# Later transposes, other PSUM banks and a new order of splits at the start of each MLP layer

**Profile.** One profiled execution on the slowest core, in us unless ns is written; L12 is line 12 of the kernel. 1 busy time (PEld: TensorE's weight loads), 2 busy tenths in 40 slices (PEclk: granted clock), 3 DMA queues, 4 the chain that ended last, 5 costly groups with the idle time before them and its releaser, 6 DMA issues. The chain is left out here.

```text
span 1347.3 us, 19355 instructions
## 1 busy us (share of the span) xinstructions
PE 1320.1 (98%) x7550; PEld 1149.8 (85%) x7550; DVE 826.6 (61%) x1061; ACT 658.7 (49%) x902; POOL 165.2 (12%) x203
## 2 busy tenths in 40 slices
PE   8999999998999999999999999999999899999997
PEld 5788888898898998978888888888889889898996
DVE  5466445477959587694344344344457785958677
ACT  5555444367556564663333313313326746557463
POOL 2121000021111222110000000000011211112220
PEclk9999999999999999999999999999999899999999
DMA  7321221568898989863222232232246889898983
GB/s 249 100 63 55 79 81 52 187 121 211 217 225 200 226 178 231 216 175 129 79 78 78 66 106 78 78 99 80 86 140 134 195 220 223 212 232 165 221 221 100
DMA packets 94206, 198.42 MB, mean 147 GB/s; under 512 B 8744, under 2 KB 25384, under 8 KB 94000
## 3 DMA queue, kind: packets, MB, share of 16 engines
q1 hardware_dynamic: 74160, 124.44, 28.2%
q0 software_dynamic: 19968, 72.90, 27.9%
HBM read 128.09 MB, written 2.11 MB: 97 GB/s over the span
## 5 line engine op out<-in xcount | busy, mean ns | idle before, releaser
L698 PE MATMUL bank<-h_ops,w 128*128 128x256 f32 x2688 | 329.0, 285 | 9.7 <-issue 9.5
L698 PEld LDWEIGHTS bank<-h_ops,w 128*128 128x128 f32 x2688 | 327.7, 194 | 11.1 <-issue 10.3
L1500 DVE TENSOR_TENSOR w<-raw_tiles,w 128x1024 fp32r<-128x1024 f32 x224 | 265.8, 1223 | 81.8 <-ACT w L1144 81.8
L723 PE MATMUL bank<-w,arena_q 128*128 128x512 f32 x1344 | 309.8, 391 | 0.0
L723 PEld LDWEIGHTS bank<-w,arena_q 128*128 128x128 f32 x1344 | 250.4, 188 | 56.1 <-DVE x L1714 5.0
L1144 ACT ACTIVATE w<-raw_tiles 128x1024 fp32r<-128x1024 f32 x224 | 225.6, 1049 | 104.7 <-PE bank L723 58.3
L1990 POOL DMA_DIRECT2D raw_tiles<-raw_tiles x128 | 110.4, 873 | 490.3 <-DVE w L1500 346.9
L1444 DVE TENSOR_TENSOR w<-raw_tiles,w 128x1024 fp32r<-128x1024 f32 x72 | 90.4, 1256 | 53.8 <-ACT w L1077 53.6
L604 PE MATMUL bank<-w,hT_hi 128*128 128x512 f32 x384 | 119.0, 391 | 1.4 <-DVE arena_q L1838 1.4
L1077 ACT ACTIVATE w<-raw_tiles 128x1024 fp32r<-128x1024 f32 x72 | 74.7, 1054 | 35.2 <-PE bank L604 28.4
L604 PEld LDWEIGHTS bank<-w,hT_hi 128*128 128x128 f32 x384 | 71.5, 188 | 16.1 <-DVE arena_q L1838 1.6
(11 more groups left out here) (168 smaller groups left out, 1777.6 us busy)
## 6 DMA issues: line engine op xcount, KB each, us to landing
raw_tiles<-raw_tiles POOLq DMA_DIRECT2D x128, 512.0 KB, 5.3
raw_tiles<-in_ffn_w_in SPq DMA_DIRECT2D x64, 512.0 KB, 5.9
raw_tiles<-in_ffn_w_out SPq DMA_DIRECT2D x64, 512.0 KB, 5.9
raw_tiles<-in_odd_w_in SPq DMA_DIRECT2D x96, 256.0 KB, 2.8
raw_tiles<-in_even_w_in SPq DMA_DIRECT2D x48, 256.0 KB, 3.5
raw_tiles<-in_odd_w_out SPq DMA_DIRECT2D x32, 256.0 KB, 2.8
x<-in_x SPq DMA_DIRECT2D x8, 512.0 KB, 6.2
raw_tiles<-in_even_w_out SPq DMA_DIRECT2D x16, 256.0 KB, 2.8
```

The costliest lines, as they stand in the source:

```text
L698: mm = pe.matmul(bank[first + b][:, 256 * m:256 * m + 256], w_slots[use_slot(use)][:, p, k, c:c + P], h_ops[:, H_BLOCK[op], q, k, :], star ...
L723: mm = pe.matmul(bank[first + t][:, :], a_ring[a_slot(g, i)][:, a, k, P * t:P * t + P], w_slots[use_slot(use)][:, b, k, :], start=(starts ...
L1500: nc.vector.tensor_tensor(w_flat(use_slot(use), 1, half), raws[raw_tile(stage, VALUES[stage % 2][i])][:, 1024 * half:1024 * half + 1024], ...
```

**Old kernel.**

| what | before |
|---|---|
| time, median of 3 runs | 1349.24 us (1349.12 to 1350.7) |
| the profiled execution: time, span | 1349.12 us, 1347.3 us |
| mean granted TensorE clock | 0.995 |
| TensorE matmuls busy | 1320.1 us (98%) |
| VectorE, ScalarE, GpSimd busy | 826.6 us (61%), 658.7 us (49%), 165.2 us (12%) |
| first-stage matmuls of the MLPs (L698), idle before them | 9.7 us, 9.5 of it "issue" |

**Computes.**

```python
def _squared_relu_mlp(h, w1, w2):
    return jnp.square(jax.nn.relu(h @ w1)) @ w2

def reference(x, norm_mix_g, norm_ffn_g, even_w_in, even_b_f, even_w_out,
              odd_w_in, odd_w_out, ffn_w_in, ffn_w_out, final_g):
    ...
    for layer in range(DEPTH):
        h = _rms_norm(x, norm_mix_g[layer])
        if layer % 2 == 0:
            x = x + _even_mixer(h, even_w_in[i], even_b_f[i], even_w_out[i], slopes)
        else:
            x = x + _odd_mixer(h, odd_w_in[i], odd_w_out[i], gammas)
        h = _rms_norm(x, norm_ffn_g[layer])
        x = x + _squared_relu_mlp(h, ffn_w_in[layer], ffn_w_out[layer])
    return _rms_norm(x, final_g)
```

**Change tried.** It has five parts. (1) The second stage's products 0, 4, 5 and 6 use banks 2 and 3 instead of 0 and 1. In the chunks after the opening one the first stage's two bank pairs swap accordingly; in the opening chunk they stay as they were, and so the second stage's product 0 there waits for the last ReLU copies (`last_relu`) instead of the first hidden sums (`h_summed`). (2) In the opening chunk the transposes of token tiles 2 and 3 move from between the two halves of product 0 to behind both. (3) In the opening chunk ScalarE and VectorE get another order: the low parts of product 1's weights are made after the evacuation of tile 2, the low part of S1 before the split of product 2's weights, and product 3's weights are split after S4, S2 and S3 are formed. The rest of the order becomes that of the other chunks. (4) The retention layer's first panel fills banks in the order 0 to 3, and the job after it waits for three evacuations instead of four. (5) Three semaphores of `part_copy` become one.

```diff
--- before.py
+++ after.py
@@ -73,13 +73,13 @@
 
 
 
-PRODUCTS = ((0, True, (-1, 6), (-1, 2), (1, 0), False),
+PRODUCTS = ((2, True, (-1, 6), (-1, 2), (1, 0), False),
             (4, True, (-1, 3), (-1, 5), (0, 1), False),
             (6, True, (-1, 2), (0, 0), (1, 0), False),
             (4, False, (0, 1), (-1, 4), (1, 1), False),
-            (0, False, (0, 0), (0, 3), (1, 1), True),
-            (0, False, (0, 4), (0, 1), (0, 1), True),
-            (0, False, (0, 5), (-1, 6), (0, 0), False))
+            (2, False, (0, 0), (0, 3), (1, 1), True),
+            (2, False, (0, 4), (0, 1), (0, 1), True),
+            (2, False, (0, 5), (-1, 6), (0, 0), False))
 LAYER_USES = 14 * CHUNKS
 W_SLOTS = 3
 A_SLOTS = 3
@@ -136,7 +136,9 @@
     return {B11: 0, T1: 0, T2: 0, B21: third, T4: third, T3: 2, B22: fourth}[value]
 
 
-FIRST_X, FIRST_Z, FIRST_Y = 2, 0, 4
+def first_x(g):
+
+    return 2 if g % CHUNKS == 0 else 0
 
 
 def sums_of(layer):
@@ -425,7 +427,7 @@
         hs_hi = sem("hs_hi")
         hs_lo = sem("hs_lo")
         h_summed = sem("h_summed")
-        part_copied = [sem(f"part_copied{n}") for n in range(3)]
+        part_copied = sem("part_copied")
         m_relu = sem("m_relu")
         last_relu = sem("last_relu")
         m_square = sem("m_square")
@@ -646,7 +648,7 @@
                             if turn == 0 and q == 0 and k % 2 == 0:
                                 pe.wait_ge(lo_split, 4 * PAN_O + k // 2 + 1)
                             for i, (a, b) in enumerate(PASSES):
-                                mm = pe.matmul(bank[(q + 2) % 4][:, c:c + 256], panel_part(3, a, k)[:, P * q:P * q + P],
+                                mm = pe.matmul(bank[q][:, c:c + 256], panel_part(3, a, k)[:, P * q:P * q + P],
                                                hT[b][:, k, c:c + 256],
                                                start=(k == 0 and i == 0), stop=(k == KT - 1 and i == 2))
                         if turn == 1:
@@ -658,7 +660,8 @@
                 layer, use = g // CHUNKS, 14 * g + i
                 norm = 2 * layer + 1
                 op, value = FIRST[i]
-                first = (FIRST_X, FIRST_Z, FIRST_Y, FIRST_Y, FIRST_X, FIRST_X, FIRST_X)[i]
+                x_bank, z_bank = first_x(g), 2 - first_x(g)
+                first = (x_bank, z_bank, 4, 4, x_bank, x_bank, x_bank)[i]
                 if g % CHUNKS == 0:
                     if op in (S1, S4, S2, S3):
                         pe.wait_ge(hs_lo, 4 * layer + (S1, S4, S2, S3).index(op) + 1)
@@ -666,9 +669,6 @@
                         pe.wait_ge(hT_lo, ht_count(norm, *{A11: (1, 0), A12: (1, 1), A22: (3, 1)}[op]))
                 for b in range(2):
                     if i == 0:
-                        if g % CHUNKS == 0 and b == 1:
-                            turn_xn(norm, 2)
-                            turn_xn(norm, 3)
                         if g % CHUNKS:
                             pe.wait_ge(last_relu, 2 * (g - 1) + b + 1)
                         else:
@@ -684,9 +684,9 @@
                         else:
                             pe.wait_ge(h_copied, 8 * layer + 6)
                     elif i == 3:
-                        pe.wait_ge(part_copied[1], 2 * g + b + 1)
+                        pe.wait_ge(part_copied, 6 * g + 2 + b + 1)
                     elif i == 4:
-                        pe.wait_ge(part_copied[0], 2 * g + b + 1)
+                        pe.wait_ge(part_copied, 6 * g + b + 1)
                     else:
                         pe.wait_ge(h_summed, 6 * g + 2 * (i - 4) + b + 1)
                     for m in range(2):
@@ -709,7 +709,7 @@
                 if g % CHUNKS or dg == 0:
                     pe.wait_ge(p_added, added(g + dg, before, t))
                 elif i == 0:
-                    pe.wait_ge(h_summed, 6 * g + t + 1)
+                    pe.wait_ge(last_relu, 2 * g + t + 1)
                 elif i == 1:
                     pe.wait_ge(h_summed, 6 * g + 4)
                 else:
@@ -729,6 +729,9 @@
 
 
                 for i in range(7):
+                    if g % CHUNKS == 0 and i == 1:
+                        turn_xn(2 * (g // CHUNKS) + 1, 2)
+                        turn_xn(2 * (g // CHUNKS) + 1, 3)
                     first_stage(g, i)
                 for i in range(7):
                     for t in range(2):
@@ -972,7 +975,7 @@
                     else:
                         pe.wait_ge(lev, LEV_O + 8 * h + q - 1)
                 elif stage == "v":
-                    pe.wait_ge(lev, LEV_O + 8 * h + (max(4, 3 + q) if isinstance(h, int) else 3 + q))
+                    pe.wait_ge(lev, LEV_O + 8 * h + 3 + q)
                 elif stage == "g":
                     if q < 2:
                         pe.wait_ge(lev, LEV_O + 8 * h + 7 + q)
@@ -1158,8 +1161,8 @@
                     act.wait_ge(s_made, sums_of(g // CHUNKS) + 4)
                 elif n == 2:
                     act.wait_ge(hs_lo, 4 * (g // CHUNKS) + 2)
-                first, (j, tokens) = (FIRST_X, FIRST_Y, FIRST_Y)[n], ((0, LOW), (1, HIGH), (1, LOW))[n]
-                nc.scalar.activation(hidden_part(j, b, tokens), pair_of(first, b), ACT.Copy).then_inc(part_copied[n], 1)
+                first, (j, tokens) = (first_x(g), 4, 4)[n], ((0, LOW), (1, HIGH), (1, LOW))[n]
+                nc.scalar.activation(hidden_part(j, b, tokens), pair_of(first, b), ACT.Copy).then_inc(part_copied, 1)
 
             def relu(g, n):
 
@@ -1172,7 +1175,7 @@
                 act.wait_ge(p_done, use_done(14 * g + 6, b))
                 if g % CHUNKS == 0:
                     act.wait_ge(hs_lo, 4 * (g // CHUNKS) + 4)
-                nc.scalar.activation(hidden_part(0, b, HIGH), pair_of(FIRST_X, b), ACT.Relu).then_inc(last_relu, 1)
+                nc.scalar.activation(hidden_part(0, b, HIGH), pair_of(first_x(g), b), ACT.Relu).then_inc(last_relu, 1)
 
             def square(g, n):
 
@@ -1201,28 +1204,24 @@
                 stage, last = 2 * g, g % CHUNKS == CHUNKS - 1
                 if g % CHUNKS == 0:
                     h_sum_hi(g // CHUNKS, S1)
+                    w_hi_both(stage, 2)
+                    h_sum_hi(g // CHUNKS, S4)
+                    h_sum_hi(g // CHUNKS, S2)
                     w_hi_both(stage, 3)
-                    h_sum_hi(g // CHUNKS, S4)
-                    part_copy(g, 1, 0)
-                    h_sum_hi(g // CHUNKS, S2)
-                    part_copy(g, 1, 1)
-                    w_hi_both(stage, 4)
                     h_sum_hi(g // CHUNKS, S3)
                     part_copy(g, 0, 0)
                     part_copy(g, 0, 1)
-                    relu(g, 0)
-                    square(g, 0)
                 else:
                     w_hi_both(stage, 2)
                     part_copy(g, 0, 0)
                     part_copy(g, 0, 1)
                     w_hi_both(stage, 3)
-                    w_hi(stage, 4, 0)
-                    relu(g, 0)
-                    w_hi(stage, 4, 1)
-                    part_copy(g, 1, 0)
-                    square(g, 0)
-                    part_copy(g, 1, 1)
+                w_hi(stage, 4, 0)
+                relu(g, 0)
+                w_hi(stage, 4, 1)
+                part_copy(g, 1, 0)
+                square(g, 0)
+                part_copy(g, 1, 1)
                 w_hi_both(stage, 5)
                 part_copy(g, 2, 0)
                 part_copy(g, 2, 1)
@@ -1277,10 +1276,9 @@
                 square_sum(norm, 2)
                 h_parts(norm, 1)
                 square_sum(norm, 3)
-                w_hi_both(stage, 1)
-                w_hi(stage, 2, 0)
+                w_hi(stage, 1, 0)
                 h_parts(norm, 2)
-                w_hi(stage, 2, 1)
+                w_hi(stage, 1, 1)
                 h_parts(norm, 3)
 
 
@@ -1384,7 +1382,7 @@
                 for q in range(4):
                     split(n + 1, q, 5 - s, jobs if q == 0 else None)
                     act.wait_ge(job_done, jobs + q + 1)
-                    src = bank[(q + 2) % 4 if isinstance(h, int) and stage == "qk" else (JOB_O + q) % 2][:, :]
+                    src = bank[q if isinstance(h, int) and stage == "qk" else (JOB_O + q) % 2][:, :]
                     if stage == "qk":
                         dst = rq_parts[:, 0, q // 2, q % 2, :]
                     else:
@@ -1613,9 +1611,6 @@
                     if kind == "out" and i == 1:
                         variance(1, q)
                         normed(1, q)
-                        if q == TT - 1:
-                            w_lo(0, 1, 0)
-                            w_lo(0, 1, 1)
                         if q >= 1:
                             h_parts(1, q - 1)
                     for st in STEPS.get(j, []):
@@ -1637,6 +1632,8 @@
                     dve.wait_ge(gate_ln, 1)
                     nc.vector.tensor_tensor_scan(negc, gate[:, 1, :], gate[:, 3, :], 0.0, ALU.add,
                                                  ALU.subtract).then_inc(negc_ready, 1)
+            w_lo(0, 1, 0)
+            w_lo(0, 1, 1)
```

(25 more changed lines are left out.)

**Predicted.** TensorE was taken as busy for nearly the whole span, so only its gaps could move the end. The terms 3.9 + 4.3 + 1.8 - 1.4 - 1.5 gave +7.1 us, 1356.3 us, range 1350.5 to 1361.5.

**Outcome.** New time over old: 1.0112, so slower.

| what | after |
|---|---|
| time, median | 1364.26 us (1364.09 to 1365.34) |
| ratio to the kernel before (1349.18 us beside it) | 1.0112, 95% interval 1.0095 to 1.0131 |
| the profiled execution: span | 1364.0 us (before: 1347.3) |
| mean granted TensorE clock | 0.988 |
| TensorE matmuls busy | 1325.8 us (97%) |

The account below looks back on a forecast made before the run.

Parts of the forecast that it names:

- The later transposes: Opening chunk of either MLP layer: transposes 3 us later, about 4.1 us to the first split half, a new gap of 2.2 us.
- what product 3 waits for: Opening chunk: the fourth weight tile, split behind three sums and two low parts, costs about 3.4 us more.
- A wait that did not come: Opening chunk: the sixth product (product 5) still waits for four splits and a hidden sum, about 2.3 us.
- small half waits: Opening chunk of either MLP layer: small waits for halves add 1 us to the new gaps.
- the bank's 0.9: Opening chunk, second stage's first product: it reuses the bank that the last ReLU copies empty, +0.9 us twice.
- the old gaps that they replace: Opening chunks: new gaps of 8.9 us replace about 5.0 and 4.6 us, so +3.9 and +4.3 us.
- A credit of 1.5 us: Clock after long gaps: its fall to 0.50 costs an estimated 1.3 and 2.5 us; shorter gaps may spare 1.5 us.
- The 1.41 us wait in the retention layer: Retention layer: the wait for the fourth query/key evacuation goes away, -1.4 us in the sum.
- The other side: Waits of the fourth and sixth products vanish and the clock never falls: about 1343 us; chance of faster 0.07.

**Why the prediction had the direction right and the size wrong.**

The kernel was forecast to become 7.1 us slower; it became 15.1 us slower.

**The main cause.** Product i is number i, counted from 0, of the seven block products of an MLP's first stage. In the opening chunk of each MLP layer, the ScalarE copies that empty product 2's PSUM banks moved behind a ReLU and two weight copies, and product 3, which needs those banks, waited 7.99 and 8.35 us for them. With these copies alone put ahead of these three the changed kernel took 1355.28 us, 5.0 us above the kernel before in place of 15.1. The ReLU needs a sum that VectorE makes of products 0 and 1 (the hidden sum), the hidden sum stands behind the split of product 3's weights, and ScalarE works in order, so a copy whose data had been in PSUM since 304.98 us or before stood behind all of it until 312.30. The Trainium skill, "PSUM — Partial Sum Buffer", section "Engine vs sequencer instructions", says that the queues of ScalarE and VectorE are strictly first in, first out. By that rule the copy can't pass the waiting ReLU, and the trace agrees: ScalarE sat idle for 1.62 us ahead of the ReLU at 310.39, with the copy, ready to go, started only at 312.30. That idle time is 1.62 of the 4.6 us by which these instructions held the copy back (307.71 to 312.30); the rest is their own work.

**The second cause.** The later transposes were judged rightly. A gap of 2.2 us before product 1 was forecast and 2.31 us measured in either layer; with the transposes alone put back it vanished and the kernel took 1360.03 us, 9.8 above the kernel before. With the transposes put back and the copies moved up it took 1349.82 us, ratio 0.9999 (0.9989 to 1.0009): the two together are the whole loss.

**The step that failed first: what product 3 waits for.** The forecast followed VectorE's program to the split of the fourth weight tile and gave product 3 a wait of about 3.4 us. That split started at 305.67, and its first half was done by about 306.9 (an estimate, half of the pair's 2.36 us), 1.9 us after product 2's end at 304.98; TensorE stood until 312.98. The diff also moves the copies on ScalarE, and the third gate of the product, the free bank, was not followed. The wait of 3.42 us that was left once the copies were moved up is close to the forecast by luck: there too the copy was what ended it, and not the split.

**A wait that did not come.** About 2.3 us were forecast before product 5, and about 1 us for small half waits. Product 5 had no wait. In every run in which product 3 waited, for 3.42 us or more, product 5 did not, and with the old order it was the other way round; the likely reason is that ScalarE and VectorE catch up while TensorE stands. Of the half waits a 0.30 us gap in the weight loads of the first layer is seen. So the gaps of one layer were 11.0 and 11.4 us (2.31 + 7.99 + 0.74, 2.31 + 8.35 + 0.75) against a forecast of 9.8 with the bank's 0.9: about 3.5 us too little in all, counting the old gaps that they replace (0.36 and 4.37 in the first layer, 4.25 in the second: 6.3 and 7.2 us net, forecast 4.8 and 5.2).

**The step that failed second: the clock.** A credit of 1.5 us was taken for a clock that would fall less. It fell twice in a layer instead of once. With the transposes put back, 120 matmuls of this stage ran in one stretch at a granted clock of 1.00 in 14.66 us, or 0.122 us each; 96 then need 11.7 us and 192 need 23.5. In the changed kernel 96 took 13.59 and 13.23 us after the 2.31 us gap, and 192 took 24.81 and 25.84 after the long one, some 7.1 us too long in all, of which about 0.3 is the small gap among the 96 of the first layer. In the kernel before, the 96 matmuls behind the old gap took 13.04 and 14.37 us, some 4.0 us too long. By this estimate the clock cost about 2.8 us more than before, where a credit of 1.5 stood. The gaps (3.5) and the clock (4.3) make about 7.8 of the 8.0 us by which the forecast was short. They are read from one execution, which took 1.5 us more than the median, so the match is good to about that.

**The steps that held.** The second stage's first product was forecast to wait 0.9 us for the last ReLU copies, and waited 0.74 and 0.75. The 1.41 us wait in the retention layer went away. The new banks with the kernel's old order took 1349.13 us, ratio 0.9996 (0.9987 to 1.0006), which is what those two terms add up to (0.74 + 0.75 - 1.41): nearly nothing.

**The other side.** Faster was thought possible if the waits of products 3 and 5 vanished and the clock never fell. Product 5's did vanish, but product 3's grew from nothing to 7.99 and 8.35 us, and the clock fell twice in a layer.

**What to carry to other kernels.**

When a diff reorders the program of an engine, list every semaphore that each product waits for (operand, weights, free bank) and follow each one back through the new order; here the one that the forecast left out was the one that ended last. Where the matmul engine waits for a bank, look at what stands ahead of the copy that frees it: here an instruction that waited for another engine, and work that came first without need. And when a gap opens early in a chain, later waits that were counted for the old timing may be absorbed by it: add the waits along the new timeline, not one by one.

**What the runs showed of the hardware.**

TensorE's granted clock fell after a gap of 2.31 us: it was 1.00 in the gap and the stretch before it, 0.81 on average from 292 to 293 us and 0.50 from 293 to 296, where the matmuls had begun again at 291.39. In the second layer, where they began again at 1033.16, it was 0.66 from 1033 to 1034 us and 0.50 from 1034 to 1036. With the transposes put back, and so without this gap, it stayed at 1.00 in these products of both layers. A gap of 1.55 us at the start of the retention layer left it at 1.00, as these windows of the kernel after show (the gap ends at 617.31):

```profile
615.80:617.30 1.50, 0.00 (x0) 0.00 (x0) 1.33 (x3) 0.62 (x2) 0.00 (x0) 1.00 0.56 172
617.30:619.30 2.00, 1.99 (x16) 1.99 (x17) 1.34 (x3) 1.15 (x2) 0.55 (x1) 1.00 0.47 178
619.30:622.00 2.70, 2.70 (x26) 2.70 (x25) 2.04 (x4) 1.08 (x2) 1.09 (x2) 1.00 0.34 46
```

The cost of the fall differed between two gaps of nearly one length: 192 matmuls after the 7.99 us gap took 24.81 us, and after the 8.35 us gap 25.84. After the first the clock was back at 1.00 by 317 us, 4.0 us after the matmuls had begun again at 312.98; after the second it was still 0.50 at 1060 us, 5.3 us after they had begun again at 1054.74. Why it rose later there is left open.
